# The order of the query tiles within a head pair of a gated causal attention

## The edit

The list of units names the tiles of each pair in another order: the same neighbours, with the narrow tile of each two ahead of the wide one. Groups of four are still counted along the list, so a group holds the same four tiles and now ends on a wide tile (6, then 4) where it ended on a narrow one (2, then 0).

```diff
-            units = [(p, t) for p in range(PAIRS) for t in (7, 3, 6, 2, 5, 1, 4, 0)]
+            units = [(p, t) for p in range(PAIRS) for t in (3, 7, 2, 6, 1, 5, 0, 4)]
```

## What the kernel has to compute

```python
def forgetting_attention(q, k, v, c):
    t = q.shape[1]
    c_h = jnp.transpose(c, (0, 2, 1))
    outs = []
    for blk in range(t // BLOCK_Q):        # 8 blocks of 128 queries
        q0 = blk * BLOCK_Q
        q1 = q0 + BLOCK_Q
        s = jnp.einsum('bqhd,bkhd->bhqk', q[:, q0:q1], k[:, :q1]).astype(jnp.float32) * ATTN_SCALE
        s = s + c_h[:, :, q0:q1, None] - c_h[:, :, None, :q1]
        causal = jnp.arange(q1)[None, :] <= (q0 + jnp.arange(BLOCK_Q))[:, None]
        s = jnp.where(causal, s, NEG_INF)
        p = jax.nn.softmax(s, axis=-1).astype(v.dtype)
        outs.append(jnp.einsum('bhqk,bkhd->bqhd', p, v[:, :q1]))
    return jnp.concatenate(outs, axis=1)
...
o = forgetting_attention(q, k_sh, v_sh, c_sh).reshape(bsz, t, D_MAIN)
main = o * jax.nn.sigmoid(u[..., D_MAIN:2 * D_MAIN])
```

## Where the time went without the edit

| What | Value |
| --- | --- |
| time, median of 3 runs | 3073.22 us (3070.31 to 3076.67) |
| the profiled execution's own time / its span | 3074.48 us / 3072.7 us |
| TensorE matmul, busy over the span | 2831.5 us, 92% |
| VectorE, busy over the span | 1561.8 us, 51% |
| ScalarE, busy over the span | 1073.1 us, 35% |
| first and last start of the minima's line (L2182) | 2028.7 us and 2230.9 us |

### Profiler output for the unedited kernel

How to read it: one execution, slowest core, us unless ns; L and a number is a source line. 1 busy time by engine, 2 the same in 40 slices (tenths; PEclk the granted TensorE clock), 3 DMA queues, 4 the chain that set the end, 5 groups by cost and what they waited for, 6 DMA issues and landing times. The chain is left out here.

```text
span 3072.7 us, 55169 instructions
## 1 busy us (share of the span) xinstructions
PE 2831.5 (92%) x23253; PEld 2278.5 (74%) x23253; DVE 1561.8 (51%) x2127; ACT 1073.1 (35%) x1876; POOL 1159.1 (38%) x1037
## 2 busy tenths in 40 slices
PE   7999688888869899999999999959989999999998
PEld 5888467777648788888887777736657788888887
DVE  6233355666542745555324778747742755544322
ACT  3111233333241533333103766635542533333000
POOL 5354033333223444445433554411102544444432
PEclk9999789999989999999999999979999999999999
DMA  5332200000014132224423232243113132224321
GB/s 198 106 103 83 95 16 24 24 24 31 3 49 144 55 110 83 82 83 128 148 77 100 56 102 91 76 137 116 71 41 112 49 113 86 85 85 160 115 72 66
DMA packets 265422, 261.19 MB, mean 85 GB/s; under 512 B 9366, under 2 KB 221452, under 8 KB 264024
## 3 DMA queue, kind: packets, MB, share of 16 engines
q1 hardware_dynamic: 258664, 236.02, 24.3%
q10 hardware_dynamic: 6032, 21.61, 2.0%
q0 software_dynamic: 480, 0.03, 0.0%
HBM read 186.80 MB, written 70.83 MB: 84 GB/s over the span
## 5 line engine op out<-in xcount | busy, mean ns | idle before, releaser
L303 POOL TENSOR_TENSOR w_lo_b<-w_raw_b,w_hi_b 128x512 fp32r<-128x512 f32 (+1 forms) x500 | 667.2, 1336 | 508.3 <-ACT w_hi_b L335 494.7
L385 PE MATMUL ps<-b_hi,w_hi_b 128*128 128x512 f32 x1540 | 607.6, 395 | 7.7 <-issue 4.1
L385 PE MATMUL ps<-b_hi,w_lo_b 128*128 128x512 f32 x1540 | 600.6, 390 | 0.0
L385 PE MATMUL ps<-b_lo,w_hi_b 128*128 128x512 f32 x1540 | 600.6, 390 | 0.0
L385 PEld LDWEIGHTS ps<-b_hi,w_hi_b 128*128 128x128 f32 x1540 | 289.9, 188 | 73.4 <-issue 8.3
L385 PEld LDWEIGHTS ps<-b_lo,w_hi_b 128*128 128x128 f32 x1540 | 289.9, 188 | 63.0 <-issue 3.6
L385 PEld LDWEIGHTS ps<-b_hi,w_lo_b 128*128 128x128 f32 x1540 | 289.8, 188 | 60.5
L299 POOL CAST w_hi_b<-w_raw_b 128x384 fp32r<-128x384 f32 (+2 forms) x170 | 99.6, 586 | 526.1 <-PE ps L357 307.5
L335 ACT ACTIVATE w_hi_b<-w_raw_b 128x512 fp32r<-128x512 f32 x330 | 205.9, 627 | 246.3 <-DVE w_raw_b L322 123.9
L357 PE MATMUL ps<-b_hi,w_hi_b 128*128 128x512 f32 x784 | 244.0, 393 | 18.3 <-DVE b_lo L2660 15.6
L357 PE MATMUL ps<-b_lo,w_hi_b 128*128 128x512 f32 x784 | 243.3, 392 | 0.0
(11 more groups left out here) (332 smaller groups left out, 5288.4 us busy)
## 6 DMA issues: line engine op xcount, KB each, us to landing
w_raw_b<-in_w_gate_up SPq DMA_DIRECT2D x88, 512.0 KB, 4.2
act_dram<-x_res SPq DMA_DIRECT2D x44, 512.0 KB, 6.0
stage<-act_dram ACTq DMA_DIRECT2D x32, 512.0 KB, 3.5
w_raw_b<-in_w_down SPq DMA_DIRECT2D x32, 384.0 KB, 3.7
w_raw_a<-in_a_w_in SPq DMA_DIRECT2D x23, 512.0 KB, 4.7
u_dram<-evac_a SPq DMA_DIRECT2D x23, 512.0 KB, 3.0
w_raw_b<-in_w_down SPq DMA_DIRECT2D x32, 320.0 KB, 3.1
w_raw_b<-in_w_out SPq DMA_DIRECT2D x16, 512.0 KB, 5.7
```

The source lines that it names most:

```text
L303: nc.gpsimd.tensor_tensor(self.wlo[:, r, 0:n, :], source, self.whi[:, r, 0:n, :].bitcast(F32), ALU.subtract).then_inc(self.w_lo, 1)
L385: mm = self.nc.tensor.matmul(self.ps[:, bank, :], w[:, r, k, :], h[:, block, k, :], start=(start and k == 0 and a == 0 and h is self.bh), ...
```

## Forecast, written ahead of the run

The matmul engine is busy 30.76 of 34 us, its work unchanged; its partners in each round change. Net about 2.1 us a pair, 12.6 us for six, plus 1.5 us for the tail: 3087 us, range 3078 to 3095 us.

## On the chip

New time over old: 1.0023, so close to no change.

The kernel after takes 3078.87 us (median of 13 runs, 3074.66 to 3084.37) against 3071.68 us before (13 runs, 3065.95 to 3076.67): a ratio of 1.0023, 95% interval 1.0015 to 1.0031. That is 7.2 us slower, between 4.6 and 9.5 us by the interval.

A forecast was written before the change was run, and what follows sets the result against it.

The forecast's parts named there:

- The main cause: Gated attention: the reciprocal and spreading of shares move into rounds of tiles 3 and 1, from 3.9 to 5.5, 3.1 to 5.0 us.
- could not start much earlier: Old order, wide tile's round: VectorE's long minima set it anyway, so TensorE's 1.65 us reciprocal wait hardly delays the next scores.
- The sizes of the four rounds: Tile 3's round 5.5 us and tile 1's 5.0 us; wide rounds give back 0.75 us (tile 7) and 1.3 us (tile 5).
- the term for tile 0's round: Tile 0's round, now with tile 5 to turn, gains 0.7 us in each pair.
- the tail: End of the gated attention, now on a wide tile: 1.5 us more, on top of six pairs.
- The strongest way to the other side: TensorE doesn't wait for the last copy; only two 1.02 us spreads move, wide rounds give back as much: 3073 us (within 0.2%: 0.13).

## Afterwards

### Why the prediction was right in kind and too large in size

It said slower, 3087 us within 3078 to 3095 us. The measured 3078.87 us is slower and at the low edge of the range: 7.2 us (4.6 to 9.5 by the interval) where some 14 us were forecast. A round below is the time from the start of one tile's scores to the start of the next tile's.

- The main cause, named in the prediction, is borne out: every fourth unit VectorE takes reciprocals and TensorE waits for them and spreads them (the group step). In the old order this falls in the rounds of wide tiles 7 and 5, in the new one in those of narrow tiles 3 and 1. With all spreads but the first left out, a pair of heads fell from 34.38 to 32.02 us in the old order and from 35.85 to 32.43 us in the new one. The step costs 2.36 us where it was and 3.42 us where it is, and that is 1.06 of the 1.47 us that each of six pairs has grown. So the kernel became slower in the main because the step moved from rounds where its wait was covered into rounds where it is bare.
- The reason why it costs less in a wide round is shown as well: without the step TensorE waited 1.53 us for the minima in tile 7's round of the old order, where it had waited 1.65 us for the reciprocal. In tile 3's round of the new order nothing came in place of the 0.78 us that it had waited: the next scores followed the turn at once. There the step costs its waits, 0.78 and 0.56 us, and its two spreads of 1.02 us, 3.38 us together.
- The prediction put it too strongly that before the change the scores behind such a step "could not start much earlier". The wait was covered by the minima, but the spread behind it was not: without the step the rounds of tiles 7 and 5 fell from 6.42 to 5.28 and from 5.63 to 4.50 us, 1.1 us each. The spread was bare in both orders; the wait was bare in the new one only.
- The sizes of the four rounds that the step leaves or enters were right: tile 3 forecast 5.5 and measured 5.51 us (VectorE's last copy there ended 4.33 us after the scores began, where 4.24 us had been taken), tile 1 5.0 and 4.92 us; the wide rounds were to give back 0.75 and 1.3 us and gave 0.83 and 1.27 us.
- The step that failed is the term for tile 0's round, "gains 0.7 us". It gained 0.11 us (2.62 to 2.73 us). The prediction read neither its length nor its gain from a row. By the two traces the one block more that TensorE turns there for each head takes 0.11 us (0.38 us for two blocks, 0.27 us for one), and a wait of 0.18 us for ScalarE went. On six pairs the term was 3.5 us too large. Tile 2's round grew by 0.22 us for the same reason, one block more for each of two heads, where nothing was counted; that is 1.3 us the other way. In all a pair grew by 1.47 us and not by 2.1 us, 3.8 us less on six pairs.
- The second term that failed is the tail, sized at 1.5 us on top of the six pairs; it added 0.33 us. From its first scores to the next stage the last pair grew by 42.06 - 40.26 = 1.80 us, and 1.47 us of that is what a steady pair grows. From the last scores to the next stage the time did grow by 1.55 us (8.51 to 10.06 us), but 1.23 us of this is the last tile's round itself (3.85 us for tile 4, 2.62 us for tile 0), which the sum of six pairs holds already.
- The whole stage grew by 9.2 us in the two traces where these terms had it grow by 14.1 us. The measured interval holds 9.2 us; no run explains the 2 us between it and the median difference of 7.2 us.
- The strongest way to the other side, that TensorE doesn't wait for VectorE's last copy and the time stays at 3073 us, did not come about by itself, but its price was right: with the reciprocal taken earlier, which removes just that wait, the new order took 3071.23 us, the time of the old one (ratio 0.9996, 0.9986 to 1.0007). The old order gained as much by the same edit, 1.55 us of a pair against 1.48 us, and took 3061.40 us: there the spread moved into the time that the minima take. So the wait for the last copy alone is not what parts the two orders; where the whole step lies is.
- What stays open is the last 0.41 us of a pair. It remains with the step left out and so belongs to the new partners in the rounds (tile 7 +0.31, tiles 2 and 1 +0.22 each, tile 0 +0.11, the others -0.45 us together). In the rounds of tiles 2 and 1 it is the block more to turn for each head, by the traces; in tile 7's VectorE's copy between the minima takes 0.69 us where it took 0.28 us. No run took these apart.

### What to carry to other kernels

Price a wait by what would end last without it, not by its length: of 8.2 us of waits for the reciprocal over four pairs in the old order, 7.6 us came back as waits for the minima when the step was left out, while 5.4 us of the same waits in the new order were bare. So put a step that one engine waits for into a round that another engine already sets, and if possible so early that its own work fits into that wait too: with the reciprocal taken earlier, a pair of the old order fell from 34.38 to 32.83 us. When work is reordered, read every round's length and its gain from rows, also those that look short: tile 0's 0.7 us was 0.11 us.

### What the runs showed of the hardware

A multiply on VectorE with both operands in SBUF stood behind GpSimd's work: four of them took 5.17 us beside 4.71 us of GpSimd's additions, which had begun 0.09 us earlier. The first two took 4.77 us of it, one behind each of the two additions. It takes both, two SBUF operands and GpSimd's work. Four multiplies with both operands in SBUF took 0.85 us where GpSimd did nothing, and in the kernel before, four with one operand in PSUM took 0.89 us in the middle of GpSimd's additions:

```profile
2120.23 4.69 POOL L2051 TENSOR_TENSOR fox_decay_masked<-fox_decay,consts_sb 128x1024 f32<-128x1024 f32 x2 [30.15 <-DMA fox_gate<-u_dram]
2122.01 0.89 DVE L2165 TENSOR_TENSOR fox_scale<-ps,fox_gate 128x128 f32<-128x128 f32 x4 [1.20 <-PE ps L2110]
```

VectorE's minima there, with the scores in PSUM and the decay in SBUF, ran beside GpSimd undisturbed as well (0.35 us for a 128x128 piece beside it and away from it). The Trainium skill, page "SBUF — State Buffer", section "Who interferes with whom", states that a VectorE instruction with two SBUF inputs contends with a GpSimd instruction that reads SBUF, and its section "Summary: rules for kernel authors" that the second one to issue is blocked in full until the first finishes; the trace agrees, with the first multiply at 2.42 us behind an addition of 2.36 us. In the old order without the spreads and with the gate multiplied by itself, it cost more than the 4.3 us by which the multiplies grew: TensorE stood 4.19 us in that round, and the granted clock behind it was 0.50, where it had been 1.00 ahead of it, that is 1.2 GHz instead of 2.4 GHz, so that the scores of tile 4 took 2.50 us where they otherwise take 1.35 us, and the pair 38.12 us. TensorE's rows of that stretch:

```profile
2127.30 1.09 PE L2092 MATMUL ps<-consts_sb,fox_prob 128*128 128x128 f32 x4 [4.19 <-ACT fox_prob L2149]
...
2128.74 2.50 PE L2068 MATMUL ps<-fox_k,fox_q 64*128 64x512 f32 x8
```

and the stretches ahead of the wait and behind it by busy times and granted clock:

```profile
2110.00:2120.60 10.60, 10.23 (x112) 7.39 (x108) 7.88 (x27) 6.02 (x14) 0.00 (x0) 1.00 0.78 292
2127.30:2131.00 3.70, 3.70 (x14) 2.29 (x14) 1.90 (x9) 0.87 (x3) 0.00 (x0) 0.50 0.00 0
```
